# A new opening for a three-block float32 kernel: pooling ahead of the modulation, modulation columns by direct matmuls, channel groups carried to the norm, and deviations spread by a repeated column

## The chip, the cores and the metric

The kernel runs on one core of one Trainium2 chip. The metric is the device time of one execution in microseconds; lower is better.

## The reference, cut to what matters

```python
c_act = silu(c)
mod = c_act @ ada_w[i] + ada_b[i]              # 1024 x 6144, six vectors of 1024
sh1, sc1, g1, sh2, sc2, g2 = split(mod, 6)
h = rmsnorm(x, mix_g[0]) * (1 + sc1) + sh1     # layer 0, x is 1024 tokens x 1024 channels
# pool_mixer: four groups of 256 channels, windows 2, 4, 8, 16
pooled = (running sum over the window) / count - h
y = einsum('bsgc,gcd->bsgd', pooled, w) * pool_scale
x = x + g1 * y
h = rmsnorm(x, mlp_g[0]) * (1 + sc2) + sh2
x = x + g2 * (square(relu(h @ w1)) @ w2)
...
```

Behind it come a gated spatial layer with its own feed-forward part, and a block with full and neighbourhood attention. All matrix products are float32 in effect: both operands are split into a high and a low part.

## The kernel before, in words

The activations stay in SBUF with channels on the 128 partitions: `X` is eight tiles (k = 0 to 7) of 128 channels by 1024 tokens, and a half is 512 tokens (`hf`). `Whi`, `Wlo`, `Hhi` and `Hlo` are the two parts of weights and activations. `product` (L1663 to L1668) issues three matmuls of 512 moving columns for each pair of tiles. Weights come in units of 1 MB through four slots of `stage`. SyncE (SP) loads a unit when the count `unit_done` shows the slot free. The order on every engine is written out by hand: `walk` (L425 on) calls the same list of steps for each of the five engines, and counts (the semaphores) tie them together.

The opening is `norm_pool` and `pool`. SP (L612) loads four units of `ada_w`, then the eight tiles of x, then the rest of the 24 units, with the pooling weights `PW` among them. TensorE (PE) makes the modulation as rows (`ada_rows`, L1736): one column of `c_act` is the weight and 512 columns of the unit are the moving operand, four float32 matmuls and so eight records for a unit. ScalarE (ACT) copies each row out (`copy_row`, L977) and `mods0` (L1753, matmul L1758) turns it into columns, sixteen float32 matmuls of one moving column each. ACT squares x (L912), GpSimd (POOL) adds the squares of one half (L773), and `stat` (L1696) sums over the partitions with one-column matmuls. `invert` (L1241) takes the reciprocal and has VectorE (DVE) write four diagonal blocks (`diag`, L1263). `spread` (L1717, matmul L1719) multiplies them with ones, which leaves the reciprocal deviation of every token on all partitions. DVE scales x (L1272), ACT applies gain and shift into `PH` (L967), and DVE forms the window sums (L1287) and the difference from the mean (L1294, L1297, L1299). ACT and DVE split the result (L960, L1315). The pool product (L1788) runs half by half over all channels, DVE adds it to x (L1386), and the second norm overlaps with it (`completed`, `norm_scaled` L1330, `norm_hi` L932, `norm_lo` L1338). The first feed-forward step `up` (L1807) waits for the `Hlo` tiles one by one, and its first ReLU on ACT (L1015, L1018) waits for all of them.

Later in the kernel the modulation vectors of layer 1 are summed by DVE in `acc` (`ada`, L1199 to L1205) and turned to columns by eight float32 matmuls (`mods`, L1685). DVE also makes the low parts of weights (L1221). `spread` and `diag` return in every norm, in `first_rstd` (L1462) and in the last scaling of the output (`scale_x`, L1643).

## Time and profile before

| | |
|---|---|
| median of three runs | 2730.84 us (2730.31 to 2732.26) |
| profiled execution, its own time | 2729.32 us |
| its span | 2727.5 us |
| mean granted TensorE clock | 0.977 |
| busy | PE 96%, PEld 77%, DVE 51%, ACT 34%, POOL 10% |
| opening, up to the first ReLU | 174.7 us of the span |

PE is busy nearly all the time, so the stretches in which its work is slow or has to wait decide the time. PEld is TensorE's weight load, which overlaps its matmuls. The granted clock is 1.00 at 2.4 GHz and 0.50 at 1.2 GHz.

### The profile page before, as it was taken

How to read it: one execution, taken by the hardware profiler on the slowest of the kernel's cores; microseconds unless marked ns; L12 is line 12 of the kernel's file. 1: busy time of each engine (PE TensorE's matmuls, PEld its weight loads, DVE VectorE, ACT ScalarE, POOL GpSimd, SP SyncE). 2: the span in 40 equal slices, each digit the busy share in tenths (PEclk: the TensorE clock that was granted, in tenths of full speed). 3: DMA queues.
4: the chain of work that ended last, by engine and by line, in shares of the span. 5: the costliest groups of instructions: out<-in, count | busy, mean ns of one | idle time of the engine just before them, and what ended most of it. 6: DMA issues, size and time to landing. Idle time of an engine off the chain costs nothing.

```text
span 2727.5 us, 34329 instructions
## 1 busy us (share of the span) xinstructions
PE 2614.6 (96%) x12380; PEld 2109.5 (77%) x12380; DVE 1379.8 (51%) x2179; ACT 915.1 (34%) x1437; POOL 285.0 (10%) x278
## 2 busy tenths in 40 slices
PE   7989999999999899899999999999999999998987
PEld 2468888888887898777888888888777897886666
DVE  2765454646445324425343534434651224998963
ACT  2442222222223312224223222222422124887741
POOL 2110000000002000010000000000010002556621
PEclk9999999999999999899999999999999999999998
DMA  8612323232101610312111111110324453346521
GB/s 299 230 62 78 108 77 108 77 108 90 64 31 71 167 53 1 124 54 70 47 46 46 47 45 62 44 49 0 108 77 125 147 144 85 93 104 162 156 78 62
DMA packets 179476, 245.24 MB, mean 90 GB/s; under 512 B 55728, under 2 KB 136752, under 8 KB 179376
## 3 DMA queue, kind: packets, MB, share of 16 engines
q1 hardware_dynamic: 179376, 243.92, 28.8%
q8 instruction: 61, 1.00, 0.2%
q14 instruction: 39, 0.32, 0.0%
HBM read 210.33 MB, written 39.58 MB: 92 GB/s over the span
## 4 chain that ended last, share of the span: by engine, by line
PE 86%; DVE 6%; issue 4%; ACT 2%; POOL 2%; DMA 1%; DVEq 0%; POOLq 0%; SPq 0%; ACTq 0%
PE banks L1666 23%; PE banks L1667 23%; PE banks L1668 23%; PE banks L1746 3%; PE banks L2012 2%; PE banks L2030 2%; DVE Hlo L1338 1%; PE banks L1853 1%; PE banks L1854 1%; PE banks L1855 1%; PE banks L2000 1%; PE banks L1999 1%; PE banks L1696 1%; DMA stage<-ada_w 1%; POOL SUM L773 1%
## 5 line engine op out<-in xcount | busy, mean ns | idle before, releaser
L1666 PE MATMUL banks<-Hhi,Whi 128*128 128x512 f32 x1792 | 715.7, 399 | 17.7 <-ACT TB L1018 6.0
L1667 PE MATMUL banks<-Hlo,Whi 128*128 128x512 f32 x1792 | 704.9, 393 | 0.0
L1668 PE MATMUL banks<-Hhi,Wlo 128*128 128x512 f32 x1792 | 704.7, 393 | 0.0
L1386 DVE SCALAR_TENSOR_TENSOR X<-banks,mod,X 128x512 f32<-128x512 f32 x512 | 381.0, 749 | 206.8 <-PE banks L1668 204.4
L1666 PEld LDWEIGHTS banks<-Hhi,Whi 128*128 128x128 f32 x1792 | 341.7, 191 | 97.7 <-issue 8.7
L1666 PE MATMUL banks<-Mhi,Whi 128*128 128x512 f32 x1024 | 401.5, 392 | 0.0
L1668 PE MATMUL banks<-Mhi,Wlo 128*128 128x512 f32 x1024 | 399.4, 390 | 0.0
L1667 PE MATMUL banks<-Mlo,Whi 128*128 128x512 f32 x1024 | 399.4, 390 | 0.0
L1667 PEld LDWEIGHTS banks<-Hlo,Whi 128*128 128x128 f32 x1792 | 341.9, 191 | 74.2 <-issue 4.2
L1668 PEld LDWEIGHTS banks<-Hhi,Wlo 128*128 128x128 f32 x1792 | 340.9, 190 | 72.7
L896 ACT ACTIVATE Whi<-stage 128x2048 fp32r<-128x2048 f32 x93 | 177.4, 1907 | 553.8 <-PE banks L1668 539.2
L1320 DVE TENSOR_TENSOR Mlo<-TA,Mhi 128x512 fp32r<-128x512 f32 x128 | 88.6, 692 | 498.6 <-ACT Mhi L1023 498.6
L1221 DVE TENSOR_TENSOR Wlo<-stage,Whi 128x1024 fp32r<-128x1024 f32 (+1 forms) x125 | 218.6, 1749 | 165.0 <-ACT Whi L896 164.8
L1668 PEld LDWEIGHTS banks<-Mhi,Wlo 128*128 128x128 f32 x1024 | 192.8, 188 | 40.4
L1666 PEld LDWEIGHTS banks<-Mhi,Whi 128*128 128x128 f32 x1024 | 192.9, 188 | 40.0 <-DVE X L1386 0.5
L1667 PEld LDWEIGHTS banks<-Mlo,Whi 128*128 128x128 f32 x1024 | 192.9, 188 | 39.8 <-issue 0.5
L1018 ACT ACTIVATE TB<-banks 128x512 f32<-128x512 f32 x128 | 76.5, 598 | 436.9 <-PE banks L1668 436.9
L812 POOL TENSOR_SCALAR probs<-probs,rden 128x1024 f32<-128x1024 f32 (+2 forms) x128 | 118.0, 922 | 362.4 <-DVE rden L1602 353.2
L1607 DVE TENSOR_TENSOR PTl<-banks,PTh 128x512 fp32r<-128x512 f32 (+2 forms) x256 | 134.7, 567 | 4.5 <-ACT PTh L1146 4.4
L2012 PEld LDWEIGHTS banks<-const,probs 128*128 128x128 f32 x800 | 88.5, 140 | 58.0 <-DVE PTl L1607 22.8
L2012 PE MATMUL banks<-const,probs 128*128 128x128 f32 x800 | 117.0, 280 | 16.6 <-POOL probs L812 10.3
L912 ACT ACTIVATE SQ<-X 128x512 f32<-128x512 f32 x96 | 60.0, 630 | 208.8 <-DVE X L1494 128.7
(170 smaller groups left out, 2909.4 us busy)
## 6 DMA issues: line engine op xcount, KB each, us to landing
stage<-w SPq DMA_DIRECT2D x64, 1024.0 KB, 5.5
stage<-ada_w SPq DMA_DIRECT2D x48, 1024.0 KB, 5.3
stage<-w_in SPq DMA_DIRECT2D x13, 1024.0 KB, 6.4
stage<-sgu_in SPq DMA_DIRECT2D x8, 1024.0 KB, 6.3
x_saved<-X SPq DMA_DIRECT2D x16, 512.0 KB, 2.7
X<-x_saved SPq DMA_DIRECT2D x16, 512.0 KB, 7.1
QS<-q_heads SPq DMA_DIRECT2D x32, 256.0 KB, 4.2
KH<-k_heads SPq DMA_DIRECT2D x32, 256.0 KB, 5.3
```

The costliest lines, as they stand in the source:

```text
L812: nc.gpsimd.tensor_scalar(out=row, in0=row, scalar1=rden[:, u % 4:u % 4 + 1], scalar2=1.0, op0=ALU.mult, op1=ALU.mult).then_inc(probs_scal ...
L896: nc.scalar.activation(Whi[:, T.n["w"] % 2, :], stage[:, s, :], ACT.Copy).then_inc(w_hi, 1)
L1018: nc.scalar.activation(TB[:, i % 2, :], A[:, i % 2, :], ACT.Relu).then_inc(a_free, 1)
L1221: ins = nc.vector.tensor_tensor(Wlo[:, w % 2, at], stage[:, u % STAGES, at], Whi[:, w % 2, at].bitcast(F32), ALU.subtract)
L1320: nc.vector.tensor_tensor(out_lo, TA[:, i % 2, :], out_hi.bitcast(F32), ALU.subtract).then_inc(lo_done, 1)
L1386: nc.vector.scalar_tensor_tensor(out=X[:, k, half(hf)], in0=Dn[:, i % D_BANKS, :], scalar=gate[:, k:k + 1], in1=X[:, k, half(hf)], op0=ALU ...
L1607: nc.vector.tensor_tensor(probs_t(PTl, u, kind, first, m), TP[:, g, 0:m * P].rearrange("p (k q) -> p k q", q=P), probs_t(PTh, u, kind, fir ...
L1666: nc.tensor.matmul(out_bank, whi, xhi, start=start, stop=False)
L1667: nc.tensor.matmul(out_bank, whi, xlo, start=False, stop=False)
L1668: return nc.tensor.matmul(out_bank, wlo, xhi, start=False, stop=stop)
L1746: ins = nc.tensor.matmul(Dn[0:1, 2 * (cc % 2) + h, :], c_act[:, 2 * q + kk:2 * q + kk + 1], stage[:, u % STAGES, kk * D + h * H:kk * D + ( ...
L2012: ins = nc.tensor.transpose(TP[:, g, k * P:(k + 1) * P], PE_[:, u % 2, a:a + P], con("ident"))
```

## The change

- SP loads x first, tile by tile with a semaphore each, then 16 units of `ada_w` (vectors 0 to 3), the first unit of `w1`, and four units of vector 4. Vector 5 is loaded and summed on DVE behind the norm.
- ACT squares whole tiles of x; PE sums all 16 half tiles with `stat` itself.
- `ada_columns` replaces the rows: each 128x128 block of a unit is the weight and one column of `c_act` moves, 16 float32 matmuls and so 32 records for a unit. `copy_row` and `mods0` go.
- The pooling is done on the normed x; ACT applies gain and shift afterwards. Tiles go in the order 6, 7, 4, 5, 2, 3, 0, 1. POOL takes over the low parts of the pooled tiles, of `PW` and of the first `w1` unit, and the whole window of group 0.
- The pool product goes group by group between the `ada_columns`; each group is added to x and squared at once. The second norm follows in the order "project", as a step of its own.
- Everywhere, `spread` takes the reciprocal deviation as a weight whose one column is repeated 128 times, against the identity: four float32 matmuls of 128 moving columns, eight records. The four writes of `diag` go.
- Where a norm follows a "project" step, ACT loads the table of the square root ahead.

```diff
-        do["norm_pool"](T)
-        T.add(u=24, mod=2, t=16, b=16, h=KT, g=1)
-        count_norm()
-        T.add(w=1)
+        do["opening"](T)
+        T.add(q=KT, st=2 * KT, n=2)
+        do["pool"](T)
+        T.add(u=21, ada=4, mod=4, w=2, c=1, b=16, h=KT, g=1, d=16)
         T.n["un"] = T.n["u"]
-        step("pool", src_in(w1[0], 0), dict(d=16, mod=1), 1)
...
-            up(0, src_in(w1[l], 1), first=True)
+            split(src_in(w1[l], 1))
             if ada_passes:
+                for q in range(4):
+                    ada(0, 5, q)
+            do["up"](T, 0, True)
+            T.add(c=1, **A4)
+            if ada_passes:
+                T.n["un"] = T.n["u"]
+                mods(0, 5)
...
-        norm(1)
+        norm(1, "project")
...
+            def opening(T):
+                for k in range(KT):
+                    sync.dma_start(X[:, k, :], x_in[k * P:(k + 1) * P, :]).then_inc(x_loaded[k], 16)
+                sync.dma_start(const[:], const_in).then_inc(const_loaded, 16)
+            def pool(T):
+                for u in range(21):
                     if u == 8:
                         sync.dma_start(PW[:].rearrange("p (a n) -> p a n", a=KT), src_pool).then_inc(pool_w_loaded, 16)
+                    src = src_in(w1[0], 0) if u == 16 else src_ada(0, (u - u // 17) // 4, (u - u // 17) % 4)
                     reach(sync, unit_done, u + 1 - STAGES)
-                    sync.dma_start(stage[:, u % STAGES, :].rearrange("p (a n) -> p a n", a=2),
-                                   src_ada(0, u // 4, u % 4)).then_inc(stage_in[u % STAGES], 16)
+                    sync.dma_start(stage[:, u % STAGES, :].rearrange("p (a n) -> p a n", a=src.shape[1]),
+                                   src).then_inc(stage_in[u % STAGES], 16)
...
+            def pool_weights_lo():
+                pool.wait_ge(pool_w_loaded, 16)
+                pool.wait_ge(w_hi, 1)
+                nc.gpsimd.tensor_tensor(Wlo[:, 0, :], PW[:], Whi[:, 0, :].bitcast(F32),
+                                        ALU.subtract).then_inc(pool_w_split, 1)
+            def first_weights_lo():
+                pool.wait_ge(unit_done, 16)
+                pool.wait_ge(w_hi, 2)
+                nc.gpsimd.tensor_tensor(Wlo[:, 1, :], stage[:, 16 % STAGES, :], Whi[:, 1, :].bitcast(F32),
+                                        ALU.subtract).then_inc(unit_done, 1)
+            def pooled_lo(n):
+                k = pooled_tile(n)
+                pool.wait_ge(hi_done, n + 1)
+                nc.gpsimd.tensor_tensor(Hlo[:, k, :], PG[:, n % 2, :], Hhi[:, k, :].bitcast(F32),
+                                        ALU.subtract).then_inc(lo_done, 1)
+            def pool_pairs(n):
+                k = pooled_tile(n)
+                x = PH[:, n % 2]
+                pool.wait_ge(tb_ready, 2 * n + 2)
+                nc.gpsimd.tensor_tensor(PO[:, k, 1:S], x[:, PAD:PAD + S - 1], x[:, PAD + 1:PAD + S],
+                                        ALU.subtract).then_inc(po_tail, 1)
+                nc.gpsimd.tensor_tensor(PO[:, k, 0:1], x[:, PAD:PAD + 1], x[:, PAD:PAD + 1],
+                                        ALU.subtract).then_inc(po_ready, 1)
+            def pool_step(T):
+                constant_term()
+                pool_weights_lo()
+                for n in range(6):
+                    pooled_lo(n)
+                pool_pairs(6)
+                squares_of(T, 0)
+                pool_pairs(7)
+                pooled_lo(6)
+                squares_of(T, 1)
+                pooled_lo(7)
+                first_weights_lo()
+                squares_of(T, 2)
+                squares_of(T, 3)
+            def squares_of(T, j):
+                for i in range(4 * j, 4 * j + 4):
+                    add_squares(T, "project", i)
...
+            def opening(T):
+                for k in range(KT):
+                    act.wait_ge(x_loaded[k], 16)
+                    reach(act, stat_done, 2 * k - 2)
+                    nc.scalar.activation(XSQ[:, k % 2, :], X[:, k, :], ACT.Square).then_inc(sq_done, 1)
+                act.wait_ge(set_ready, 6)
+                for hf in range(NH):
+                    act.wait_ge(stat_done, 2 * KT - 1 + hf)
+                    reach(act, rstd_own, hf)
+                    nc.scalar.activation(std[:], stats(hf)[:, 0:4], ACT.Sqrt, scale=1.0 / D,
+                                         bias=epsc[:, 0:1]).then_inc(std_ready, 1)
+            def scaled(n):
+                k = pooled_tile(n)
+                act.wait_ge(po_ready, n + 1)
+                reach(act, po_tail, n - 5)
+                reach(act, lo_done, n - 1)
+                nc.scalar.activation(PG[:, n % 2, :], PO[:, k, :], ACT.Identity, scale=gain[:, 0, k:k + 1],
+                                     bias=shift[:, k:k + 1]).then_inc(pooled_g, 1)
+                act.wait_ge(pooled_g, n + 1)
+                nc.scalar.activation(Hhi[:, k, :], PG[:, n % 2, :], ACT.Copy).then_inc(hi_done, 1)
+            def pool(T):
                 act.wait_ge(pool_w_loaded, 16)
                 nc.scalar.activation(Whi[:, 0, :], PW[:], ACT.Copy).then_inc(w_hi, 1)
-                act.wait_ge(gain_ready, T("g", 1))
-                def pooled_hi(k):
...
+                act.wait_ge(gain_ready, 1)
+                act.wait_ge(shift_ready, 1)
+                for n in range(6):
+                    scaled(n)
+                squares_of(T, 0)
+                scaled(6)
+                squares_of(T, 1)
+                scaled(7)
+                act.wait_ge(stage_in[16 % STAGES], 16 * (16 // STAGES + 1))
+                nc.scalar.activation(Whi[:, 1, :], stage[:, 16 % STAGES, :], ACT.Copy).then_inc(w_hi, 1)
+                squares_of(T, 2)
+                squares_of(T, 3)
+            def squares_of(T, j):
...
+                if j == 0 and then is not None:
+                    act.wait_ge(set_ready, 6)
+                    nc.scalar.activation(root[:], epsc[:, 0:1], ACT.Sqrt)
...
-                dve.wait_ge(rstd_own, T("n", hf + 1))
-                reach(dve, rstd_ready, T("n", hf))
-                if T.n["n"] == 0:
...
+            def opening(T):
+                for hf in range(NH):
+                    invert(T, hf)
...
+            def normed(n):
+                k = pooled_tile(n)
                 for hf, bank in enumerate((B7, B6)):
-                    invert(T, hf)
-                    dve.wait_ge(rstd_ready, T("n", hf + 1))
-                    for k in range(KT):
...
+                    dve.wait_ge(rstd_ready, hf + 1)
+                    if n >= 2:
+                        reach(dve, po_ready, n - 1)
+                    nc.vector.scalar_tensor_tensor(out=PH[:, n % 2, PAD + hf * H:PAD + (hf + 1) * H],
+                                                   in0=X[:, k, half(hf)], scalar=0.5 if k < 2 else 1.0, in1=bank,
+                                                   op0=ALU.mult, op1=ALU.mult).then_inc(tb_ready, 1)
+            def pooled(n):
+                k = pooled_tile(n)
+                group, last, reach_back = k // 2, PH[:, n % 2, :], 1
                 dve.wait_ge(set_ready, 6)
-                for k in range(KT):
-                    dve.wait_ge(ta_ready, T("t", 2 * k + 2))
...
+                dve.wait_ge(tb_ready, 2 * n + 2)
+                for j in range(group + 1):
+                    chained(nc.vector.tensor_tensor(PS[:, j % 2, PAD:], last[:, PAD:],
+                                                    last[:, PAD - reach_back:PAD + S - reach_back], ALU.add))
+                    last, reach_back = PS[:, j % 2, :], 2 * reach_back
+                chained(nc.vector.scalar_tensor_tensor(out=PO[:, k, :], in0=last[:, PAD:],
+                                                       scalar=1.0 / WINDOWS[group], in1=PH[:, n % 2, PAD:],
+                                                       op0=ALU.mult, op1=ALU.subtract))
+                chained(nc.vector.tensor_tensor(PF[:], last[:, PAD:PAD + 16],
+                                                con("invc")[:, group * 16:(group + 1) * 16], ALU.mult))
+                nc.vector.tensor_tensor(PO[:, k, 0:16], PF[:], PH[:, n % 2, PAD:PAD + 16],
+                                        ALU.subtract).then_inc(po_ready, 1)
+            def first_mods(cc, n, units):
+                dve.wait_ge(unit_done, units)
+                at = slice(cc * KT, (cc + n) * KT)
+                sums_of = A[:, 0, 0:2 * KT] if n == 2 else pool_columns(cc)
+                nc.vector.tensor_tensor(mod[:, 0, at], sums_of, col("ada_b0")[:, at], ALU.add).then_inc(mod_done, 1)
+            def pool(T):
+                for n in range(6):
+                    normed(n)
+                    pooled(n)
+                    if n == 2:
+                        first_mods(0, 2, 8)
+                        T.add(mod=1)
+                        make_gain(T, 0)
+                        T.add(mod=-1)
+                normed(6)
+                normed(7)
+                first_mods(2, 1, 12)
+                dve.wait_ge(mod_done, 2)
+                chained(nc.vector.tensor_tensor(pg[:], mod[:, 0, 2 * KT:3 * KT], col("pool_scale"), ALU.mult))
+                for j in range(3):
+                    add_pooled(j)
+                first_mods(3, 1, 16)
+                T.add(u=17, mod=3)
+                for q in range(4):
+                    ada(T, 0, 4, q)
+                    T.add(u=1, ada=1)
+                    if q == 1:
+                        add_pooled(3)
+                mods(T, 0, 4)
+                T.add(u=-21, ada=-4, mod=-3)
+            def add_pooled(j):
+                for i in range(4 * j, 4 * j + 4):
+                    hf, k = i % 4 // 2, KT - 2 - 2 * j + i % 2
+                    dve.wait_ge(d_ready, i + 1)
+                    nc.vector.scalar_tensor_tensor(out=X[:, k, half(hf)], in0=Dn[:, i % D_BANKS, :],
+                                                   scalar=pg[:, k:k + 1], in1=X[:, k, half(hf)],
+                                                   op0=ALU.mult, op1=ALU.add).then_inc(d_free, 1)
...
             def spread(T, hf, bank):
-                pe.wait_ge(diag_ready, T("n", hf + 1))
-                nc.tensor.matmul(bank, ones[:], diag[:], start=True, stop=True).then_inc(rstd_ready, 1)
+                pe.wait_ge(rstd_own, T("n", hf + 1))
+                if T.n["n"] == 0:
+                    pe.wait_ge(const_loaded, 16)
+                along_columns(bank).then_inc(rstd_ready, 1)
+            def along_columns(bank):
+                for t in range(4):
+                    ins = nc.tensor.matmul(bank[:, t * P:(t + 1) * P], rstd[:, t:t + 1].broadcast_to([P, P]),
+                                           con("ident"), start=True, stop=True)
+                return ins
...
+            def ada_columns(u):
+                cc, q = u // 4, u % 4
                 if u == 0:
                     pe.wait_ge(c_ready, 1)
-                if q == 0:
-                    reach(pe, row_copied, 2 * cc - 2)
+                if u == 8:
+                    pe.wait_ge(std_ready, 2)
+                if u == 12:
+                    pe.wait_ge(mod_done, 1)
                 pe.wait_ge(stage_in[u % STAGES], 16 * (u // STAGES + 1))
-                for kk in range(2):
-                    for h in range(2):
-                        ins = nc.tensor.matmul(Dn[0:1, 2 * (cc % 2) + h, :], c_act[:, 2 * q + kk:2 * q + kk + 1],
...
+                for k in range(2):
+                    for j in range(KT):
+                        at = k * D + j * P
+                        ins = nc.tensor.matmul(pool_columns(cc)[:, j:j + 1], stage[:, u % STAGES, at:at + P],
+                                               c_act[:, 2 * q + k:2 * q + k + 1],
+                                               start=q == k == j == 0, stop=q == 3 and k == 1 and j == KT - 1)
                 ins.then_inc(unit_done, 1)
 
-            def mods0(T, pair):
-                pe.wait_ge(row_copied, 4 * pair + 4)
...
+            def opening(T):
+                for k in range(KT):
+                    pe.wait_ge(sq_done, k + 1)
+                    for hf in range(NH):
+                        stat(T, hf, XSQ[:, k % 2, half(hf)], k == 0, k == KT - 1)
+                ada_columns(0)
+                spread(T, 0, B7)
+                spread(T, 1, B6)
...
+            def pool_group(T, j):
+                g = 3 - j
+                for i in range(4):
+                    hf, d, n = i // 2, i % 2, 4 * j + i
+                    reach(pe, d_free, n - D_BANKS + 1)
+                    for kk in range(2):
+                        pe.wait_ge(lo_done, 2 * j + kk + 1)
+                        ins = product(Dn[:, i, :], weights(T, (2 * g + kk) * 2 * P + d * P),
+                                      (Hhi[:, 2 * g + kk, half(hf)], Hlo[:, 2 * g + kk, half(hf)]),
+                                      kk == 0, kk == 1)
+                    ins.then_inc(d_ready, 1)
+                    if n == 14:
+                        pe.wait_ge(tb_ready, 2 * KT)
+                        first_seven(T, "project", 0)
+                    if n == 15:
+                        eighth(T, "project", 0)
+            def pool(T):
+                for u in range(1, 10):
+                    ada_columns(u)
                 pe.wait_ge(pool_w_split, 1)
-                pe.wait_ge(row_copied, 10)
-                for hf in range(NH):
-                    for k in range(KT):
...
+                pool_group(T, 0)
+                for u in range(10, 13):
+                    ada_columns(u)
+                pool_group(T, 1)
+                for u in range(13, 15):
+                    ada_columns(u)
+                pool_group(T, 2)
+                ada_columns(15)
+                pool_group(T, 3)
+                T.add(u=21, mod=3)
+                mods(T, 0, 4)
+                T.add(u=-21, mod=-3)
```

## Rows read from the trace of the kernel before

**Rows 1.** The page: busy time of TensorE and its weight loads.

```profile
PE 2614.6 (96%) x12380; PEld 2109.5 (77%) x12380; DVE 1379.8 (51%) x2179; ACT 915.1 (34%) x1437; POOL 285.0 (10%) x278
```

**Rows 2.** Busy time by stretch: stretch, its length, busy engines, granted clock, DMA, GB/s.

```profile
0.00:28.44 28.44, 15.57 (x32) 2.78 (x32) 0.00 (x0) 4.50 (x8) 1.98 (x12) 0.99 0.95 361
28.44:114.92 86.48, 85.50 (x260) 24.84 (x261) 59.89 (x81) 35.07 (x49) 13.91 (x11) 0.96 0.79 269
114.92:175.35 60.43, 50.82 (x213) 40.17 (x212) 40.78 (x65) 26.48 (x40) 15.31 (x12) 0.86 0.13 44
```

**Rows 3.** Timeline, end of the second norm: start, duration, engine, line.

```profile
158.96 0.75 DVE L1338 SCALAR_TENSOR_TENSOR Hlo<-NB,mod,Hhi 128x512 fp32r<-128x512 f32 x1
172.17 2.08 DVE L1338 SCALAR_TENSOR_TENSOR Hlo<-NB,mod,Hhi 128x512 fp32r<-128x512 f32 x3
175.35 0.50 PE L1666 MATMUL banks<-Hhi,Whi 128*128 128x512 f32 x1 [2.08 <-ACT TB L1018]
```

**Rows 4.** One-column matmuls L1758, weight loads alone: stretch, length, busy (count), clock.

```profile
57.66:61.35 3.69, 3.64 (x32) 1.00 0.86 284
124.14:126.80 2.66, 2.66 (x24) 0.99 0.25 100
126.80:128.70 1.90, 1.89 (x9) 0.50 0.00 0
```

**Rows 5.** TensorE in three stretches: length, busy (count), granted clock.

```profile
61.90:65.30 3.40, 3.40 (x6) 0.50 0.00 0
94.30:97.70 3.40, 3.40 (x9) 1.00 0.22 90
225.00:250.00 25.00, 25.00 (x112) 1.00 0.35 127
```

**Rows 6.** Timeline and chain around the sums of squares at 868 us.

```profile
867.80 2.04 PEld L1696 LDWEIGHTS banks<-ones,SQ 128*128 128x128 f32 x8
...
870.98 0.43 PE banks L1668
```

**Rows 7.** Timeline, first weight loads of the kernel, and the first DMA of the chain.

```profile
8.96 0.13 PEld L1746 LDWEIGHTS banks<-stage,c_act 128*1 128x1 f32 x1 [0.73 <-issue]
11.98 0.08 PEld L1746 LDWEIGHTS banks<-stage,c_act 128*1 128x1 f32 x1 [0.34 <-issue]
...
1.19 5.98 DMA stage<-ada_w
```

**Rows 8.** Chain of waits, dense matmuls at half clock, and layer-1 columns (`mods`).

```profile
130.35 0.43 PE banks L1666
273.57 1.68 PE banks L1685 x16
```

**Rows 9.** DVE and POOL by shape: count, busy us, mean ns, idle before.

```profile
L1287 DVE TENSOR_TENSOR PS<-PH 128x1024 f32<-128x1024 f32 x8 | 9.8, 1221 | 4.0 <-ACT PH L967 4.0
L1221 DVE TENSOR_TENSOR Wlo<-stage,Whi 128x2048 fp32r<-128x2048 f32 x61 | 139.9, 2293 | 165.0 <-ACT Whi L896 164.8
L1205 DVE SCALAR_TENSOR_TENSOR acc<-stage,c_act,acc 128x1024 f32<-128x1024 f32 x24 | 30.8, 1285 | 0.9
L821 POOL TENSOR_TENSOR bias<-bias,mask 128x736 f32<-128x736 f32 x16 | 28.3, 1767 | 0.0
```

**Rows 10.** Timeline: DVE beside a running POOL instruction.

```profile
1986.78 1.29 POOL L798 TENSOR_TENSOR COS<-QN,rope 128x512 f32<-128x512 f32 x1 [5.86 <-DVE QN L1533]
1987.33 1.28 DVE L1543 TENSOR_TENSOR RF<-COS,RT 128x512 f32<-128x512 f32 x1
...
2048.79 0.69 DVE L1543 TENSOR_TENSOR RF<-COS,RT 128x512 f32<-128x512 f32 x1
```

**Rows 11.** Timeline: diagonals and table load of later norms and the end.

```profile
143.04 2.63 DVE L1263 TENSOR_SCALAR diag<-const,rstd 128x128 f32<-128x128 f32 x4
...
1216.54 1.28 ACT L924 ACT_TABLE_LOAD   x1
...
2715.66 0.88 DVE L1263 TENSOR_SCALAR diag<-const,rstd 128x128 f32<-128x128 f32 x4
```

236 lines of the change are left out of this document (62 added, 174 removed).

## The prediction, written before the changed kernel ran

> **What bounds the kernel now.** I read the page first: TensorE is busy for 96% of the span [rows 1], so a change pays only where PE idles or works slowly. The busy time by stretch shows where that is [rows 2]. Up to 28.44 us the DMAs run flat out (361 GB/s). From there to 114.92 PE is busy for 85.5 of 86.5 us with the modulation rows. In the pool product and norm, to 175.35, it is busy for 50.8 of 60.4 us at a mean clock of 0.86. The end of the norm goes at DVE's pace: its low parts start every 1.32 us (from 158.96 to 172.17, ten steps), and PE continues at 175.35 behind the first ReLU [rows 3]. The change takes the eight units of vectors 4 and 5 off PE (8 x 3.4 us) and the row copies with them; the dense products behind the opening stay as they are. So the question is what the new opening costs PE.
>
> **The price of a one-column matmul.** The new PE work is nearly all of it one moving column on a 128-column weight. Two prices are in the trace. At full clock 24 records take 2.66 us, 0.11 us each; at half clock nine take 1.90 us, 0.21 each [rows 4]. Which applies? PE never idled in the batch at 57.66, and right behind it the clock stood at 0.50 for 3.4 us [rows 4, 5]. In the batch at 124.14 it fell in mid-batch. A third batch, of the same length and ending at 94.30, did not lower it [rows 5], and the L1685 columns between dense products ran at the full price, 16 in 1.68 us [rows 8]. So short runs of one-column work next to dense work are harmless and long ones are not. Those weights had one row, the new ones have 128. The sums of squares have 128 rows too: behind eight of them, taken at half clock with dense matmuls in front and behind, the matmuls still stepped by 0.43 us [rows 6], which is the half-clock step [rows 8]; the full step is 25 us / 112 = 0.223. I take it that one-column work neither raises the clock nor holds it. The kernel also starts cold: the first weight loads lie 0.86 us apart, later ones 0.42 [rows 7].
>
> The Trainium skill speaks against this in two places ("TensorE: Matmul & The Clock Gate"). Its closing table advises keeping TensorE continuously busy to get and hold the full clock; by that the new stretches, in which PE never waits, would run full. Its section on LDWEIGHTS gives 128 columns / 1.2 = 107 ns whatever the clock; by that a unit would cost about 3.4 us in either state. The trace disagrees with both: the clock fell behind a batch without a gap, and a load step was 0.21 us at half clock [rows 4, 5].
>
> **The change, step by step**, to the point at which the second feed-forward step begins on PE. Before, that is 175.35 plus two tiles of 24 dense matmuls: 175.35 + 48 x 0.227 = 186.2 us.
> 1. First x tile: a 1 MB load lands 5.98 us behind its issue at 1.19 [rows 7]; half as much comes 1.5 us earlier at 361 GB/s, at 5.7. ScalarE's square of it: 1.1. PE starts at 6.8. x is then ahead of PE (1.5 us a tile against 3.4).
> 2. Sixteen half tiles of sums, 128 records x 0.213 = 27.3: to 34.1. Before, POOL did 12 of 16 of these sums for PE.
> 3. Unit 0, 32 x 0.213 = 6.8: 40.9. The two spreads, 8 records each, wait for one another through the one `rstd`: 3.9 in all, 44.8. The first Sqrt and its table lie beside unit 0.
> 4. Units 1 to 9, 9 x 6.8: 106.1. DVE has pooled three tiles by about 67 and then waits for unit 7, at 92.5, for gain. That wait sits in front of the other five tiles on its queue.
> 5. POOL now makes low parts. Per element it takes 1.767/736 = 2.4 ns [rows 9]: 4.9 us for `PW`, 2.5 for a tile, where DVE takes 2.3 and 1.2. And the two block each other: with POOL running, a DVE add of two SBUF tensors took 1.28 us instead of 0.69 and ended just behind POOL's [rows 10]. From 92.5 on they alternate: PW's low part, then a DVE add (1.22), a POOL tile (2.5). Two tiles are ready at 105.5, just in time.
> 6. Group 0 of the product, 24 dense matmuls out of a cold clock. All cold is 10.2 us, all full 5.4; in the trace the clock came back after some 3.4 us, which gives 7.0: 113.1.
> 7. Units 10 to 12: some 35 records at 0.11 (the batch at 124.14 kept it for 24 [rows 4]), the other 61 at 0.213, 16.9: 130.0. Group 1, 7.0: 137.0. Units 13, 14, 10.1: 147.1. Group 2: 154.1. Unit 15, still warm, 3.6: 157.7. DVE adds group 0 at about 130 and POOL's eighth low part ends near 151, so both stay just ahead of PE.
> 8. Now PE leaves the path. POOL's low part of the `w1` unit waits for unit 15: 4.9, 162.7. DVE's vector-4 units wait for it (count 17). Two units are 0.75 + 3 x 1.28 = 4.6 [rows 9], but POOL's four adds of squares of group 2 (1.29 each) alternate with them: 8.6, 171.3. Only then, by DVE's order, is group 3 added to x; the add, square, POOL's add: 2.6, 173.9, with PE waiting after tile 14. Sum (1.7), tile 15 cold (2.6): 178.2, an add 0.7 (as the unblocked 0.69), the two other units 5.2: 184.1.
> 9. `mods`, 16 records cold: 3.4. Sums of half 1: 3.4. Spread and its latency: 2.0. DVE starts the norm at 192.9. None of it overlaps with a product as before: 16 steps of 1.32 and ends of 0.3 put the last low part at 214.2 against 174.25 before.
> 10. DVE makes the low part of the next weights (2.3), then vector 5 (0.75 + 7 x 1.28 = 9.7); PE, which would be ready at 225.9, waits for these and turns the columns: 228.5. The fourth load of vector 5 waits for a slot until 216.8 and lands by 222.4, hidden.
>
> The opening: 228.5 - 186.2 = +42.3 us.
>
> **Later spreads.** Eight loads of 128 columns are as long as the two records they replace. What goes is the diagonal: 0.88 us alone, 2.63 beside POOL [rows 11]. It lies in DVE's stream at each norm's second half, in both halves of the last scaling, and for some norms in both. Two table loads of 1.28 come off ScalarE, one wholly on the path, one under the eighth sum. Where DVE sets the pace I count 0.9 for a diagonal, where PE stood waiting 1.4, and for a table load 1.3. Norm 2: 0.9 + 1.4; norm 3: 2 x 0.9 + 1.3 and 0.5 for latencies; norm 4: 0.9; `first_rstd`: 0.9; the end: 2 x 0.9 + 0.6. That is -10. At least -5 (only the second halves), at most -15 (if the avoided idle also keeps the clock up).
>
> **Sum.** 2729.3 (the profiled execution's own time, 1.8 over its span) + 42.3 - 10 = 2761.6. The profiled execution lies 1.5 us under the median of the runs, so 2763 us.
>
> **Rivals.**
> A, the forecast above.
> B, one-column work with 128-row weights holds the full clock. Then the sums end at 23 (x now paces them), unit 7 at 54, and the path goes over DVE and POOL, which still alternate: `add` of group 0 by 91, unit 15 at 113.7, and the last part, 65.8 us in A, is 6 shorter. 178.5 against 186.2: -7.7, with the later -10 a gain of 18, 2713 us. The two rules of the Trainium skill named above come to this. For it: nothing in the trace is a long batch with 128 rows. Against: [rows 6], and that a batch with no gap lost the clock. The point between A and B is about two thirds of the one-column records at full price; above that the change is faster.
> C, as A, but the four product groups are too short to get the clock back: 3 x 3.2 more, and small waits between the groups, 2775. Against: in the trace the clock came back within dense runs.
> D, as A, but DVE and POOL don't hinder each other, as the later pair without POOL (0.69) would have it [rows 10]: step 8 is 4 shorter and step 5 hides, 2758. The pair beside POOL speaks against.
> E, the change doesn't do what it says: the clock holds for part of the stretches and the sides cancel, within 5 us of before.
>
> **Chances.** A 0.60, C 0.17, D 0.12, B 0.08, E 0.03. What a measurement of this kernel can tell from no change is about 0.2%, 5.5 us. Faster 0.08, same 0.03, slower 0.89. The range: low end A with the later saving at -15 and step 8 without blocking, 2763 - 5 - 5, and 6 for clock returns that come early: 2747. High end C with the later saving at -5 and 2 for waits: 2782. That leaves B and E out, and a little on either side.
>
> **What would show it.** Right: a granted clock near 0.5 from the start to about 105 us and again behind each group; one-column records 0.21 us apart; some 27 us for the sums of squares; DVE idle for about 25 us in front of the gain; DVE adds of 1.2 us that last 2.5 to 3.7 beside POOL; ScalarE's first ReLU near 214; later norms shorter by 1 to 4 us each. Wrong: a clock of 1.00 in the `ada_columns`, with records 0.11 apart, would make the opening shorter than before and the sign false. If the clock is half but the ReLU comes by 200, steps 8 and 9 were priced too high; if by 225 or more, POOL and DVE block each other for longer than one instruction at a time.

## The result, and the profile after

The changed kernel takes 2760.09 us (median of four runs, 2757.15 to 2760.75) against 2731.18 (2730.31 to 2732.26): a ratio of 1.0104 with a 95% interval of 1.0086 to 1.0121, 28.9 us slower. The forecast was 2763 in a range of 2747 to 2782. The profiled execution took 2760.37 us with a span of 2758.6, 31.1 over the span of before.

The page: TensorE's busy share is what it was [rows 1], in a longer span. A high share says nothing about how slow its records are.

```profile
PE 2649.0 (96%) x12816; PEld 2227.6 (81%) x12816; DVE 1383.5 (50%) x2123; ACT 905.5 (33%) x1411; POOL 307.9 (11%) x287
```

The busy time by stretch (stretch, length, busy engines with counts, granted clock, DMA, GB/s) answers to [rows 2]:

```profile
0.00:28.44 28.44, 22.30 (x105) 22.33 (x105) 0.00 (x0) 9.94 (x10) 1.81 (x16) 1.00 0.80 309
28.44:114.92 86.48, 86.14 (x402) 84.44 (x401) 44.28 (x43) 12.81 (x12) 16.99 (x6) 1.00 0.40 134
114.92:186.72 71.80, 56.91 (x266) 51.62 (x265) 38.23 (x41) 20.69 (x26) 35.05 (x21) 0.68 0.44 138
```

The clock column of the first two rows must not be believed here: 105 records in 22.3 us are 0.212 us each, the half-clock step of [rows 4]. The profile prints 1.00 until it has recorded a first change of the clock, and in this execution none comes before the clock rises within the first group of the product. One of the experiments below shows it. From 114.92 on the column counts, and says 0.68 where before it said 0.86 [rows 2].

The chain of waits (start, length, engine, tile, line), up to the first group of the pool product and then around the last:

```profile
6.14 27.44 PE banks L1778 x128
33.58 6.83 PE banks L1840 x32
40.41 1.93 PE banks L1808 x8
...
42.66 2.08 PE banks L1808 x8
44.74 47.59 PE banks L1840 x224
...
160.27 4.56 POOL Wlo L821
164.83 1.25 POOL SUM L796
...
176.05 1.84 PE banks L1778 x8
...
185.38 1.29 DVE acc L1286
186.72 3.57 PE banks L1767 x16
...
217.42 0.58 ACT TB L1098
230.85 1.68 PE banks L1767 x16
```

From 6.14 to 92.33 the chain is TensorE, with one-column work and the two spreads. From 160.27 it runs over POOL and DVE. TensorE works through group 3 beside them and then mostly stands: it waits 10.01 us in front of the sum at 176.05 and 4.89 in front of the columns at 186.72. The first ReLU comes at 217.42 instead of 174.72, and the second feed-forward step starts at 230.85 + 1.68 = 232.5 instead of 186.2. So the opening is 46.3 us longer, and what lies behind it 15.2 shorter.

The timeline of DVE and POOL behind the gain (start, length, engine, line, operation, count) shows the blocking:

```profile
92.83 4.54 POOL L815 TENSOR_TENSOR Wlo<-PW,Whi 128x2048 fp32r<-128x2048 f32 x1
97.33 9.94 POOL L827 TENSOR_TENSOR Hlo<-PG,Hhi 128x1024 fp32r<-128x1024 f32 x3
...
92.35 0.17 DVE L1379 TENSOR_TENSOR mod<-banks,cols 128x16 f32<-128x16 f32 x1 [25.41 <-PE banks L1840]
...
92.64 1.28 DVE L1352 SCALAR_TENSOR_TENSOR PH<-X,banks 128x512 f32<-128x512 f32 x2
94.03 4.43 DVE L1363 TENSOR_TENSOR PS<-PH 128x1024 f32<-128x1024 f32 x1
98.50 6.55 DVE L1363 TENSOR_TENSOR PS<-PS 128x1024 f32<-128x1024 f32 x2
```

DVE had stood 25.41 us in front of the gain, the 25 of the forecast. A DVE add of two SBUF tiles takes 1.22 us alone [rows 9]. Beside POOL's 4.54 us it took 4.43, and the next two 3.3 each, as long as POOL's three. The two scalings of X, whose other input lies in PSUM, took their usual 0.64 each. The Trainium skill says this ("SBUF — State Buffer", section "SBUF: two separate sides"): a DVE operation with two SBUF inputs and a GpSimd operation that reads SBUF take turns on one pair of ports, for the whole instruction. The trace agrees, the case with PSUM included.

Behind the opening, the reciprocals of the deviations are good markers, since every kernel has the same fourteen. Of before and then of after, in the timeline of DVE: the second of norm 2, the second of `first_rstd`, and the last of the kernel.

```profile
885.78 0.17 DVE L1257 RECIPROCAL rstd<-std 128x4 f32<-128x4 f32 x1
2618.93 0.17 DVE L1465 RECIPROCAL rstd<-std 128x4 f32<-128x4 f32 x1
2715.45 0.17 DVE L1257 RECIPROCAL rstd<-std 128x4 f32<-128x4 f32 x1
```

```profile
928.23 0.17 DVE L1339 RECIPROCAL rstd<-std 128x4 f32<-128x4 f32 x1
2654.08 0.16 DVE L1552 RECIPROCAL rstd<-std 128x4 f32<-128x4 f32 x1
2747.33 0.17 DVE L1339 RECIPROCAL rstd<-std 128x4 f32<-128x4 f32 x1
```

The distance falls from 46.3 to 42.4, 35.1 and 31.9 us, and is 31.1 at the end.

### The profile page after: what moved, and what is told of

Its sections match the earlier page's. It is cut to its first block, busy times and chain, and to the rows that moved or that the text cites. A ratio compares the mean times of both kernels' runs of the same rounds, so it can differ in the third digit from the quotient of the medians.

```text
span 2758.6 us, 35102 instructions
## 1 busy us (share of the span) xinstructions
PE 2649.0 (96%) x12816; PEld 2227.6 (81%) x12816; DVE 1383.5 (50%) x2123; ACT 905.5 (33%) x1411; POOL 307.9 (11%) x287
## 4 chain that ended last, share of the span: by engine, by line
PE 85%; DVE 6%; issue 4%; POOL 3%; ACT 2%; DMA 1%; DVEq 0%; POOLq 0%; SPq 0%; ACTq 0%
PE banks L1747 22%; PE banks L1749 22%; PE banks L1748 22%; PE banks L2123 2%; PE banks L2105 2%; PE banks L1840 2%; PE banks L1778 2%; DVE Hlo L1435 1%; PE banks L2093 1%; PE banks L2092 1%; PE banks L1946 1%; PE banks L1947 1%; PE banks L1948 1%; POOL SUM L796 1%; DVE PS L1363 1%
## 5 line engine op out<-in xcount | busy, mean ns | idle before, releaser
L2105 PE MATMUL banks<-const,probs 128*128 128x128 f32 x800 | 116.3, 279 | 17.2 <-POOL probs L892 10.9
L1226 ACT ACTIVATE PTh<-banks 128x512 fp32r<-128x512 f32 (+2 forms) x256 | 118.7, 503 | 31.0 <-PE banks L2105 28.0
```

Source lines behind the costliest of these rows:

```text
L1226: nc.scalar.activation(probs_t(PTh, u, kind, first, m), TP[:, g, 0:m * P] .rearrange("p (k q) -> p k q", q=P), ACT.Copy).then_inc(th_done, 1)
L2105: ins = nc.tensor.transpose(TP[:, g, k * P:(k + 1) * P], PE_[:, u % 2, a:a + P], con("ident"))
```

## The experiments

Four questions: is the opening slow because of the clock (A), or because of the form of the matmul or of DVE and POOL; what do its front and its end cost; where do the 15 us behind it come from; and is there a version that beats both kernels. Where a kernel ran once, spans are compared (2758.6 for the changed one, 2727.5 for before). All ratios are to the kernel before, which ran beside each of them with medians between 2731.0 and 2733.6. So a difference to the changed kernel's 2760.09 is good to some 2 us.

### The spreads alone

```diff
-                for t in range(4):
-                    ins = nc.vector.tensor_scalar(out=diag[:, t * P:(t + 1) * P], in0=con("ident"), ...
-                nc.tensor.matmul(bank, ones[:], diag[:], start=True, stop=True).then_inc(rstd_ready, 1)
+                for t in range(4):
+                    ins = nc.tensor.matmul(bank[:, t * P:(t + 1) * P], rstd[:, t:t + 1].broadcast_to([P, P]),
+                                           con("ident"), start=True, stop=True)
```

> The kernel before with one part of the change: every spread takes the reciprocal deviation as a weight whose one column is repeated, and the writes of the diagonal go; the opening stays as it was. By the terms of the prediction the diagonals are worth 0.9 + 1.4 (norm 2), 2 x 0.9 + 0.5 (norm 3), 0.9 (norm 4), 0.9 (first_rstd) and 2 x 0.9 (end), 8.2 us in all; the first norm, which the change rebuilds, has them too and adds some 2. Theory: 9 us under before, about 2722 (2716 to 2727). Rival 1: the part of the changed kernel behind the opening came out 15 us shorter, not 10, and all of it is this edit (idle avoided also keeps the granted clock up): 14 to 17 us under before. Rival 2: DVE is not what the spreads wait for, and the eight weight loads cost PE more than the two matmuls did: within 3 us of before.

Measured: 2718.27 us, ratio 0.9948 (0.9934 to 0.9961), that is 14.2 us faster (10.7 to 18.0). The theory said 9, and rival 1 has the number. It does not have the place, since it wanted all of it behind the opening. The third ReLU of the first feed-forward part comes near the end of the opening. In the timeline of ScalarE, of before, of this run and of the next one:

```profile
181.13 0.60 ACT L1018 ACTIVATE TB<-banks 128x512 f32<-128x512 f32 x1 [2.68 <-PE banks L1668]
```

```profile
174.89 0.60 ACT L1018 ACTIVATE TB<-banks 128x512 f32<-128x512 f32 x1 [4.28 <-PE banks L1654]
```

```profile
178.23 0.60 ACT L1021 ACTIVATE TB<-banks 128x512 f32<-128x512 f32 x1 [4.29 <-PE banks L1657]
```

Here it comes 6.2 us sooner than in before, and the span is 16.7 shorter (2710.8; the profiled execution is the fastest of the five, 2712.60). So in this profile the spreads win 6.2 us in the opening, which the changed kernel builds anew, and 10.5 behind it, against the changed kernel's 15.2.

The end of the kernel shows why a spread can be worth more than its diagonal. In before TensorE ended its sums at 2708.99, waited 1.74 us and spread in two records. In this run it waited 0.83 and spread in eight. These are the rows ahead of that spread and of the spread itself, in before and in this run (stretch, length, busy with count, granted clock, DMA, GB/s):

```profile
2706.40:2710.70 4.30, 2.59 (x23) 0.99 0.00 0
2710.73:2712.80 2.07, 2.04 (x2) 0.50 0.00 0
```

```profile
2692.30:2695.76 3.46, 2.63 (x26) 1.00 0.00 0
2695.76:2696.90 1.14, 1.12 (x8) 1.00 0.00 0
```

At equal clock the two forms cost the same: the old one took 1.09 us in before too, at 145.81, where the granted clock was 1.00, and 2.05 at 158.45, where it was 0.50. So at this place the diagonal cost its own 0.9 us, and the half clock of the spread behind it another 0.9. That the longer wait is what lowered the clock is argued and not shown: the spread at 145.81 ran at 1.00 behind a wait of 3.16 us, and the last spread of this run took 2.07 again, behind one of 2.90.

> The same, and with it the square root's table loaded ahead in each feed-forward part that a norm of the order project follows. Theory: two table loads of 1.28 us leave the path, one wholly, one in part: 1.3 to 2.6 us under the run with the spreads alone, so 11 us under before. Rival: the whole of the 15 us by which the part behind the opening got shorter comes from these two edits: 15 or more under before.

The further edit, on top of the spreads:

```diff
+                if j == 0 and then is not None:
+                    act.wait_ge(set_ready, 6)
+                    nc.scalar.activation(root[:], epsc[:, 0:1], ACT.Sqrt)
```

Measured: 2713.86 us, 0.9936 (0.9923 to 0.9950), by the ratio 17.5 us under before (13.7 to 21.0), where the theory said 11 and the rival 15 or more. In its profile the third ReLU comes 2.9 us sooner than in before and the span is 17.2 shorter, which leaves 14.3 behind the opening. So the two edits together account for nearly all of the changed kernel's 15.2, and the spreads alone for about two thirds. The interval overlaps that of the spreads alone, so what the table load is worth by itself is not settled. In the profiled executions its first ReLU came 3.3 us later (170.22 against 166.90), with the same code up to there, and the spans are 2710.3 and 2710.8: what it gained at norm 3 cannot be told from such shifts.

### Is it the clock?

```diff
+                if 0 < u < 8:
+                    for k in range(2):
+                        for h in range(2):
+                            ins = nc.tensor.matmul(Dn[0:1, 2 * k + h, :], c_act[:, 2 * q + k:2 * q + k + 1],
+                                                   stage[:, u % STAGES, at:at + H], start=True, stop=True)
```

> The changed kernel, but units 1 to 7 of the opening go through PE as rows (four float32 matmuls of 512 moving columns), not as 16 matmuls of one moving column; channels 128 to 1023 of c are left out of vectors 0 and 1 and the rows are not turned to columns. Theory (the granted clock is what the one-column form costs): the records step by 0.42 us at full clock after some 3.4 us of dense work, a unit 3.4 us instead of 6.8, the gain comes at about 92.5 - 7 x 3.4 + 3.4 (the extra 16 records of unit 4 and the way up) = 72, and group 0 starts some 18 to 20 us sooner, near 87, after which DVE and POOL set the pace. Span 12 to 20 us shorter. Rival (the price lies in loads of 128 columns, not in the clock, so that only the form counts): the same gain time, but group 0 and what follows keep the same steps; the two part in the units 8 and 9: by the theory they begin at full clock, 0.11 us a record for some time; by the rival they step by 0.21 from the first. Second rival (the opening is bound by the loads): units come every 2.9 us or more and the gain not before 80.

Measured: 2735.12 us, span 2732.7, 25.9 under the changed kernel, where 12 to 20 were expected. Three stretches of TensorE in it (stretch, length, busy, granted clock, DMA, GB/s): units 1 to 3; the rows of units 4 to 7; and units 8 and 9, again in the one-column form:

```profile
40.98:52.50 11.52, 11.52 (x25) 1.00 0.47 148
54.37:68.20 13.83, 13.83 (x34) 1.00 0.98 340
68.19:79.70 11.51, 11.51 (x66) 0.61 0.64 221
```

(The first of these rows prints 1.00 for records of which a part ran at half clock: 24 in 11.58 us are 0.48 each, against 0.43 in the second.) The rows of units 4 to 7 took 3.46 us a unit, half of the 6.8 in the changed kernel. The gain was ready at 68.30 (expected 72) instead of 92.35. Behind the dense rows the first one-column records ran at the full step, and then the clock fell: 64 in 11.6 us, against 13.7 had all been at 0.213. That is the theory's mark, not the rival's. Group 0 started at 79.66, not 87: I had put POOL and DVE behind the gain too high.

> The changed kernel with half the one-column matmuls of the opening: each unit of vectors 0 to 3 is multiplied with the first of its two columns of c only, so half the channels of c are left out of these vectors. Theory (the records cost 0.213 us each and all of them up to group 0 are on the path): the first ten units take 3.4 us instead of 6.8, the gain comes 8 x 3.4 = 27 us sooner, at 65, and group 0 of the product begins not at 106 - 34 = 72 but when POOL has made two tiles, some 11 us behind the gain, at 76 to 78. The whole opening gets 28 to 35 us shorter, the kernel about level with before or a little under it. Rival (DVE and POOL, which hold one another up behind the gain, set the pace of the middle): the opening gets shorter by no more than the 20 us or so that unit 7 came sooner less what PE then waits, under 20 us.

```diff
-                for k in range(2):
+                for k in range(1):
```

Measured: 2722.04 us, span 2720.2, 38.4 under the changed kernel, more than the 28 to 35 expected. The gain came at 64.65 as worked out, and group 0 waited for POOL, as the timeline of TensorE shows at its first product:

```profile
73.11 0.77 PE L1747 MATMUL banks<-Hhi,Whi 128*128 128x512 f32 x1 [1.67 <-POOL Hlo L827]
```

With 1.58 us more in front of the second, at 76.31, TensorE waits 3.3 us in all there, so POOL and DVE are next in line but cost little; the rival (under 20 us) falls. The expectation had left out most of units 10 to 15, which took 31.6 us in the changed kernel and were halved too. Even so, the second feed-forward step starts at 194.1, behind the 186.2 of before, and the time lies above the 2718.3 of the old opening with the new spreads: with half of its one-column records left out, the new opening is not shorter than the old one.

> The changed kernel with idle dense work put between the one-column matmuls of units 0 to 9: eight float32 matmuls of 512 moving columns (16 records) ahead of unit 0 and three in each unit. They cost PE 2 x 0.223 x 2 = 0.9 us each at full clock, 1.7 at half (float32 records of 512 columns stepped by 0.42 at full clock). Theory: the one-column records are slow because the clock is half; dense work between them holds it, they step by 0.11, a unit takes 3.6 + 4 x 0.85 = 7.0 us, nearly the 6.8 of the changed kernel although it holds twice the work. Rival 1: one-column records with 128 rows step by 0.21 whatever the clock: 6.8 + 3.4 = 10.2 us a unit with dense records at 0.42. Rival 2: three dense matmuls in each unit do not hold the clock: everything at half, 6.8 + 6.8 = 13.6 us a unit. The sums of squares in front stay at 27 us in all three.

```diff
+                        if u < 10 and (k * KT + j) % 5 == 0:
+                            dense(u)
...
+            def dense(u):
+                nc.tensor.matmul(Dn[:, 3, :], ones[:], stage[:, u % STAGES, 0:H], start=True, stop=True)
```

(There are four in each unit, where the expectation says three; the eight ahead of unit 0 are not shown in the cut.) Measured: 2814.41 us, span 2812.3. The chain of waits shows both levels in one kernel, for ten one-column records (L1845) and two dense ones (L1851) each:

```profile
45.21 1.01 PE banks L1845 x10
46.22 0.97 PE banks L1851 x2
...
96.68 1.92 PE banks L1845 x10
98.60 1.92 PE banks L1851 x2
```

And the one-column records alone, from 86 on (stretch, length, busy of matmuls and loads, granted clock, DMA, GB/s):

```profile
86.00:118.23 32.23, 16.20 (x76) 18.49 (x76) 0.50 0.27 87
```

0.101 us a record at one level and 0.192 at the other, with the dense records by their side going from 0.97 to 1.92: the price of the one-column form follows the clock, and rival 1 is out. But the dense work did not hold it. Behind the sixteen dense records the steps were those of the full clock up to 57.6, then of either, and from 86 to 118 the clock stood at 0.50, although half of TensorE's time was dense. A unit took 13.7 us there (from 90.92 to 104.58), the 13.6 of rival 2. So rival 2 is right for that stretch, and dense work in between is no cure here.

> The changed kernel with ten idle float32 matmuls of 128 columns (20 records) in the 4.8 us in which PE waits for the first square of x. Theory: PE starts at half clock and one-column work does not raise it; twenty records of 128 columns do for a short while if they are enough, so that the first sums run at 0.11 us a record until the clock falls again: at best some 30 records, 3 us. Rival: they are too few, or the clock is not ready to rise so early: no difference (within 1 us).

```diff
+                pe.wait_ge(set_ready, 6)
+                for n in range(10):
+                    nc.tensor.matmul(Dn[:, 3, 0:P], ones[:], ones[:], start=True, stop=True)
```

Measured: 2756.09 us, 1.0085 (1.0068 to 1.0102), 4.0 us under the changed kernel; the sums of squares took 24.48 us instead of 27.44, the 3 us of the theory. More useful is the clock column, stretch by stretch:

```profile
6.20:10.00 3.80, 3.80 (x33) 3.80 (x33) 0.00 (x0) 2.11 (x2) 0.00 (x0) 0.92 1.02 415
10.00:35.00 25.00, 25.00 (x119) 25.00 (x118) 0.18 (x1) 7.09 (x8) 0.41 (x2) 0.50 0.58 230
```

Here the clock rose before the sums and fell in them, so the profile has a change to show, and prints 0.50 from 10 us on, where the changed kernel's page has 1.00, with the same 0.21 us a record. (The row from 35 to 60 has 0.50 too.) The half clock of the opening, which the forecast put down from the steps alone, is seen directly.

### The front and the end of the opening

> The changed kernel, but DVE adds the eight squared tiles of x (seven adds of two 128x1024 tiles, 1.22 us each) and PE sums over the partitions once for each half, 16 records instead of 128. Theory (the sums cost their 27.4 us because one-column records step by 0.213 from the start, and all of it is on the path): the last tile of x lands near 17, its square and the add bring that to 19.5, the two sums take 3.4, so unit 0 starts at 23 instead of 33.58; everything behind it moves with it until DVE and POOL set the pace: 8 to 11 us under the changed kernel. Rival: the units of ada_w are not there yet, as x now hides their loads (unit 0 behind x at 20, then one each 2.9 us, against 6.8 us of work a unit): no more than 5 us. Second rival: what is won in front is waited for later, since the windows on DVE behind the gain take as long as before; in the changed kernel units 1 to 9 ended with no wait, so I give this little.

```diff
+                for k in range(1, KT):
+                    dve.wait_ge(sq_done, k + 1)
+                    nc.vector.tensor_tensor(XSUM[:], XSQ[:, 0, :] if k == 1 else XSUM[:], XSQ[:, k % 2, :],
+                                            ALU.add).then_inc(x_summed, 1)
...
-                    for hf in range(NH):
-                        stat(T, hf, XSQ[:, k % 2, half(hf)], k == 0, k == KT - 1)
+                for hf in range(NH):
+                    stat(T, hf, XSUM[:, half(hf)], True, True)
```

Measured: 2751.59 us, 1.0074 (1.0059 to 1.0090), 8.5 us under the changed kernel. The sums began at 23.12, not 19.5, since square and add of each tile took turns (2.4 us a tile), and unit 0 at 26.66 instead of 33.58. Those 6.9 us reached the columns of vector 5 as 7.6 (223.22 against 230.85), a little under the 8 to 11 of the theory.

> The changed kernel with the end of its opening put in another order: DVE, not POOL, makes the low part of the first w1 unit, and group 3 is added to x (three tiles at once, the fourth behind the first unit of vector 4) ahead of the units of vector 4. Measured in the changed kernel: POOL's low part 4.56 us from 160.27, then four adds of squares that alternate with four operations of DVE on vector 4, PE idle for 10.01 us in front of the sum at 176.05, and the columns of vector 4 at 186.72. Theory (this serial stretch costs the opening what step 8 said): DVE ends vector 4 at about 167 + 2.3 + 10.3 + 4 adds of 0.7 = 180, 6 to 7 us sooner, and the sums of tile 14 come some 7 us sooner: 5 to 10 us under the changed kernel. Rival: the last units of vector 4 are then the last to come in any order, because POOL's eight adds of squares now meet them as well: within 3 us of the changed kernel.

```diff
                 first_mods(3, 1, 16)
+                add_pooled(3, 0, 3)
+                nc.vector.tensor_tensor(Wlo[:, 1, :], stage[:, 16 % STAGES, :], Whi[:, 1, :].bitcast(F32),
+                                        ALU.subtract).then_inc(unit_done, 1)
                 for q in range(4):
                     ada(T, 0, 4, q)
-                    if q == 1:
-                        add_pooled(3)
+                    if q == 0:
+                        add_pooled(3, 3, 4)
```

Measured: 2750.11 us, 1.0064 (1.0048 to 1.0079), 10.0 under the changed kernel; in the opening it is 6.1 (the columns of vector 5 at 224.75), as expected. In the timeline of DVE the last units of vector 4 are now one run at 1.28 us each, with POOL at rest, and the norm's columns follow at 179.5 instead of 186.7.

> The two before in one kernel. Theory: they lie at two ends of the opening and add up, 13 to 20 us under the changed kernel, 2740 to 2747. Rival: one hides the other: no more than 10 us under it.

Measured: 2750.51 us, 1.0068 (1.0052 to 1.0083). By the whole time the rival is right: no more than either alone. In the opening the two do add up in the main: the columns of vector 5 stand at 218.85, 12.0 under the changed kernel, more than the rival's 10 and less than the theory's 13. Comparing the same instructions of the three kernels with those of the changed one shows what happened. The advance of 6.1 (the last group first), 7.6 (sums on DVE) and 12.0 us (both) stays the same to 0.1 us up to norm 2. Then, in the norms between 905 and 1300 us and once more near 2060, it moves in steps of 0.5 to 3 us, in either direction, and it arrives at the end as 9.0, 8.5 and 9.0. The code there is the same in all of them; what differs is when it comes. I did not test the cause. The steps lie where TensorE has gaps and the granted clock changes (between 0.91 and 0.95 on average from 850 to 1300 in before), which fits a clock that falls or does not fall in a gap according to when the gap comes.

> The three changes to the opening that helped, in one kernel: rows for units 1 to 7 (with the same part of the computation left out as there), sums of squares on DVE, and group 3 ahead of vector 4. In the opening they were worth 25, 7.6 and 6.1 us alone. Theory: the rows took out half-clock time in the middle, the sums in front, the order behind, so they add up to 35 to 39 us, and the kernel ends 33 to 38 us under the changed one, near 2725: still above the kernel before with the spreads alone (2718), although the turning of the rows is left out. Rival: with unit 7 done at about 57, the loads are late (unit 0 behind x at 20, then one each 2.9 us: unit 7 not before 43, unit 9 not before 50) or DVE and POOL set the pace from there on, and it ends less than 30 us under the changed kernel.

Measured: 2721.61 us, 0.9953 (0.9937 to 0.9970): 38.5 under the changed kernel, at the upper end of the theory's 33 to 38 (in the opening it is 39.1, with the columns of vector 5 at 191.71), and with part of the computation left out still no faster than the old opening with the new spreads.

### A part of the new opening in the old one

> The kernel before with the spreads and the early table, and with the one part of the new opening that takes work off PE: the four units of vector 5 are summed on DVE behind the second norm, not by PE as rows ahead of the pool product. PE has 4 x 3.4 = 13.6 us less in the opening, but DVE's last pooled tile ends at 116 in the kernel before and now sets the pace: the pool product's first half can end no sooner than some 2 us behind that, 118 against 126, so 7 to 8 us come out; the wait for vector 5 and its eight columns cost 2.6 + 1.7 as in the changed kernel. Theory: 2 to 6 us under the run without this part. Rival: the idle that this puts in front of the last group lowers the granted clock in the pool product and takes it back: no difference or slower.

```diff
-                for u in range(24):
+                for u in range(20):
                     ada_rows(T, u // 4, u % 4)
...
+                for q in range(4):
+                    ada(0, 5, q)
+            do["up"](T, 0, True)
...
+                mods(0, 5)
```

Measured: 2712.84 us, 0.9936 (0.9922 to 0.9949): no difference to the run without this part. The timeline of ScalarE shows where I had put a wait:

```profile
103.43 1.06 ACT L990 ACTIVATE rows<-banks 1x512 f32<-1x512 f32 x2 [10.15 <-PE banks L1750]
```

In moving the copy of the last row one tile ahead, I queued the gain of the sixth tile behind it (it starts at 104.40), and with it DVE's windows. So the last run moved it back.

> The run with vector 5 behind the norm, but ScalarE copies the row of vector 4 one tile later, where the kernel before does it too. In the run before it ScalarE stood 10.15 us in front of that copy (for TensorE's row, at 103.43), with the sixth and seventh tile's gain and shift queued behind it, so DVE's last pooled tile came at 121 instead of 116. Theory: that stall took back what the shorter opening of TensorE won; without it DVE's last tile is back at 116, half 0 of the pool product ends near 119 against 126, and after the wait for vector 5 and its columns (4.3 us) some 2 to 4 us are left: about 2710, against 2712.8 and 2713.9. Rival: the idle in the pool product costs what it gives (granted clock), or DVE, which must do vector 5 as well, is the bound: within 1 us of the run before it.

```diff
-                    if k in (1, 3, 5):
-                        copy_row({1: 2, 3: 3, 5: 4}[k])
+                    if k in (1, 3, 6):
+                        copy_row({1: 2, 3: 3, 6: 4}[k])
```

Measured: 2708.49 us, 0.9918 (0.9904 to 0.9932), the fastest of all, 22.5 us under before and 4.4 under the run with the copy ahead. The two intervals overlap a little in the whole time; in the opening, which is where the edit lies, the second norm 1 reciprocal comes at 148.9 against 153.6. ScalarE now waits 3.69 us for the row, and TensorE's wait for DVE in front of the last group is 7.67 us instead of 13.91:

```profile
116.69 0.80 PE L1661 MATMUL banks<-Hhi,Whi 128*128 128x512 f32 x1 [7.67 <-DVE mod L1312]
```

Whether moving vector 5 pays at all is less sure than the stall. Against the run without it, 2713.86 us, the time is 5.4 us lower, but those intervals overlap too (0.9923 to 0.9950 there). The two kernels with the spreads, whose code up to that reciprocal is the same, have it at 150.42 and 153.74, so one profile cannot settle 5 us there either.

## Why the prediction was right, point by point

| step | predicted us | measured |
|---|---|---|
| 1, PE starts | 6.8 | 6.14 |
| 2, sums end | 34.1 | 33.58 |
| 3, spreads end | 44.8 | 44.74 |
| 4, gain | 92.5 | 92.35 |
| 4, unit 9 ends | 106.1 | 105.8 |
| 6, group 0 ends | 113.1 | 113.17 |
| 7, unit 12; group 1 | 130.0; 137.0 | 130.46; 137.47 |
| 7, group 2; unit 15 | 154.1; 157.7 | 156.56; 160.18 |
| 8, POOL's low part; vector 4 ends | 162.7; 184.1 | 164.83; 186.7 |
| 9, norm starts; last low part | 192.9; 214.2 | 195.7; 216.9 |
| 10, columns of vector 5 done | 228.5 | 232.5 |

**Steps 1 to 4** hold to 0.7 us. The one quantity behind them, 0.213 us for a one-column record with 128 rows, came from nine records in a batch that had just lost the clock, and 448 one-column records up to group 0 bear it out.

**Steps 5 and 6** hold: the second tile was ready near 104 and the group took 7.34 us for 7.0. The reason why the blocking did no harm there is that TensorE was slower still; with half the columns it shows, as 3.3 us.

**Step 7** was 2.5 us short. By the steps of the records in the timeline, from 0.43 us to 0.23, the clock came back 3.9 us into group 0 (at 109.76), 3.1 into group 1 and 5.7 into group 2; I had taken 3.4 for each. So group 1 took the 7.0 us of the forecast, and group 2 8.3. Units 10 to 12 were 0.4 us longer than priced, and units 13 and 14 0.7. These rows are roughly the stretches of group 0, units 10 to 12, group 1, units 13 and 14, and group 2 (the first records of groups 1 and 2 start at 130.46 and 148.30); the first row still has the false 1.00:

```profile
105.83:113.17 7.34, 7.34 (x26) 1.00 0.43 143
113.17:130.18 17.01, 17.01 (x96) 0.60 0.38 124
130.18:137.47 7.29, 7.29 (x27) 0.77 0.51 146
137.47:148.44 10.97, 10.97 (x66) 0.63 0.30 96
148.44:156.56 8.12, 8.12 (x25) 0.66 0.41 129
```

**Steps 8 and 9** have the right mechanism and the right length: 26.5 us from unit 15 to the end of vector 4 (predicted 26.4), 30.2 from there to the last low part (30.1). The order of group 3 and POOL's low part cost 7.2 us of that by experiment (the columns of vector 4 at 179.52 against 186.72), of which 6.1 reach the columns of vector 5.

**Step 10** was 1.3 us short: TensorE started at half clock again behind its wait for the ReLU and reached the columns at 230.7, where DVE's vector 5 had just ended at 230.1. The two came together, where I had TensorE waiting for DVE. The step's own terms (214.2 + 2.3 + 9.7 + 1.7) make 227.9; 0.6 us of its 228.5 is named nowhere.

**The later saving** was put at -10 and measured at -15.2, at the bound. This is the mis-sized term, by 5.2 us. The two edits that it names do carry it: put into the kernel before, they saved 14.3 us behind the opening. Read norm by norm, `first_rstd` and norm 4 came as priced (some 1.0 each for 0.9), norm 2 was 3.9 for 2.3, norm 3 4.9 for 3.6 and the end 4.0 for 2.4. These sizes are rough, since kernels with the same code there shift against each other by up to 3 us. The mechanism named at the bound, idle avoided that keeps the clock up, is seen at one spread at the end of the kernel, where it doubled what the diagonal was worth; that it makes up the rest is not shown. The opening 4.0 us too short and the later part 5.2 us too long nearly cancel. That is luck: the sum is 3 us off, nearer than its two halves.

**The rivals.** B needed the full clock in the one-column work, which the steps and the clock column of the warm start exclude. The two places of the Trainium skill that come to B ("TensorE: Matmul & The Clock Gate", its closing table and its section on LDWEIGHTS) are not borne out here: 47.59 us without a gap stayed at half clock, and loads of 128 columns stepped by 0.21 us at half clock and 0.10 to 0.11 at full. C is out: the groups got the clock back, though late. D is out by the timeline: DVE's adds took as long as POOL's instructions. E is out too: it put the kernel within 5 us of before, and it is 28.9 slower, with no stretch of the one-column work up to group 0 at full clock.

## What to carry to other kernels

A form of work costs what it costs at the clock that it leaves behind: price small matmuls by records of a trace that were taken in a long run of the same kind, not by the ones that stand singly between dense work. If a change has several parts, price each against the old kernel: here one small part, the spreads, was worth some 14 us in the kernel before, and all the rest together cost some 43. In moving a wait on an in-order engine, list what is queued behind it; a copy moved ahead by one tile put 10.15 us of standing on ScalarE, and the opening came out as long as without the change around it.

## What the runs showed that I had not expected

- The page's clock column is 1.00 until the first recorded change. In the changed kernel that covers some 110 us at half clock; the mean clock of its profile, 0.973, hides them, and the kernel with the warm start, 4.0 us faster, shows 0.956 (and 0.975 in one of its four runs). The step between records tells the truth where the column cannot.
- Four float32 matmuls of 512 columns in each unit, half of TensorE's time, did not bring the clock back in 32 us once it was down (0.50 from 86 to 118), while the plain groups of dense work got it back within 3 to 6.
- Kernels with the same code behind their openings differ there by up to 3 us, in steps at the norms. Differences in an opening are best read at its own end; in the whole time 12.0 us arrived as 9.0 and 6.1 as 9.0. Even there one profile is not enough for small ones: the two kernels with the spreads, with the same code up to the first ReLU, reached it 3.3 us apart.
